# Layer two's later tiles of an expert: nested conditionals instead of nested counted loops on TensorE

## The diff under test

The branch for tiles of 32 rows, with its two nested loops, is deleted. Layer two then takes the code that layer one has: the second tile, the third tile and a body in one counted loop from the fourth on, each written out inside the condition of the one before. A tile in layer two is 64 gate and up matmuls, 2 transposes, 16 matmuls of `spread`, 32 down matmuls and 1 transpose. The first tile of each expert, all other engines and all transfers have the same code.

```diff
@@ -988,14 +988,6 @@
                     n = pe.value_load(more[0:1, bass.ds(e, 1)], min_val=0, max_val=MAXJ[l] - 1)
                     pe.wait_ge(gu_in[slot], 32 * use)
                     unit(slot, prev_slot, prev_use)
-                    if TILES[l] == 32:
-                        with pe.If(n > 0):
-                            with pe.Fori(0, (MAXJ[l] + 1) // 3) as o:
-                                with pe.If(o * 3 < n):
-                                    with pe.Fori(0, 3) as j:
-                                        with pe.If(o * 3 + j < n):
-                                            unit(slot, slot, use)
-                        return
                     with pe.If(n > 0):
                         unit(slot, slot, use)
                         with pe.If(n > 1):
                             unit(slot, slot, use)
                             with pe.If(n > 2):
                                 with pe.Fori(3, MAXJ[l]) as j:
                                     with pe.If(j < n + 1):
                                         unit(slot, slot, use)
```

## The program it belongs to

```python
def _grouped_moe(h, router_w, router_b, w_gate, w_up, w_down):
    gates = _route(h, router_w, router_b).astype(h.dtype)
    y = jnp.zeros_like(h)
    for e in range(N_EXPERTS):
        act = jax.nn.silu(h @ w_gate[e]) * (h @ w_up[e])
        y = y + gates[:, e:e + 1] * (act @ w_down[e])
    return y
```

## Where the time went without the edit

| | before |
|---|---|
| median of 3 runs | 1092.93 us (1092.12 to 1094.68) |
| the profiled execution, its own time | 1093.16 us |
| its span in the trace | 1091.2 us |
| mean granted TensorE clock | 0.903 |
| TensorE matmul busy | 877.3 us, 80% |
| TensorE on the chain that ended last | 61% |
| DMA on that chain | 22% |
| issue on that chain | 5% |

### Its profile

The page is one execution under the profiler, slowest core; times in us unless marked ns, Lnnn a source line. Parts: engine busy times, 40 slices in busy tenths (PEclk is TensorE's granted clock), DMA queues, the critical chain, the costliest instruction groups (busy, mean ns, idle before and its releaser), DMA issues.

```text
span 1091.2 us, 14974 instructions
## 1 busy us (share of the span) xinstructions
PE 877.3 (80%) x5691; PEld 395.4 (36%) x5692; DVE 403.6 (37%) x931; ACT 229.0 (21%) x457; POOL 195.1 (18%) x241
## 2 busy tenths in 40 slices
PE   3999999699408899999998189898947986565875
PEld 2543333244302233333332044465423543232443
DVE  1197878647401111211211233685341322111223
ACT  3154434421200000000000242476220000000001
POOL 0176767500040011111110500000011000000000
PEclk9899999899659899999999689899959988877998
DMA  9999775992775999758999824501396789999960
GB/s 360 345 369 413 284 294 203 411 415 111 308 279 193 420 405 419 287 186 352 402 422 435 308 91 174 211 21 31 145 364 229 292 309 408 408 409 408 407 259 38
DMA packets 68108, 322.66 MB, mean 296 GB/s; under 512 B 5039, under 2 KB 13279, under 8 KB 51550
## 3 DMA queue, kind: packets, MB, share of 16 engines
q1 hardware_dynamic: 54560, 278.41, 64.2%
q0 software_dynamic: 12992, 43.14, 10.4%
q10 hardware_dynamic: 510, 0.51, 0.2%
HBM read 299.94 MB, written 22.18 MB: 295 GB/s over the span
## 4 chain that ended last, share of the span: by engine, by line
PE 61%; DMA 22%; DVE 5%; issue 5%; ACT 4%; POOL 2%; SPq 1%; POOLq 0%; DVEq 0%; ACTq 0%
DMA W<-in_moe_w_up 19%; PE bank L915 16%; PE bank L839 10%; PE bank L876 8%; PE bank L927 7%; PE bank L1047 5%; PE bank L855 2%; PE bank L784 2%; PE bank L1079 2%; PE bank L1096 2%; PE bank L949 2%; POOL P L501 1%; POOL xs_d L528 1%; ACT W L746 1%; DMA P<-xs_d 1%
## 5 line engine op out<-in xcount | busy, mean ns | idle before, releaser
L915 PE MATMUL bank<-W,P 128*32 128x256 f32 (+1 forms) x2240 | 269.3, 494 | 74.9 <-DMA W<-in_moe_w_up 45.7
L915 PEld LDWEIGHTS bank<-W,P 128*32 128x32 f32 (+1 forms) x2240 | 104.4, 130 | 215.7 <-issue 189.3
L1335 DVE COPY P<-bank 128x256 f32<-128x256 f32 (+1 forms) x48 | 26.5, 553 | 318.0 <-PE bank L784 318.0
L927 PE MATMUL bank<-W,P 128*32 128x256 f32 (+1 forms) x1120 | 126.8, 450 | 0.6 <-DVE P L1351 0.6
L839 PE MATMUL bank<-W 128*128 128x512 f32 x256 | 114.0, 605 | 1.6 <-DVE W L1153 1.6
L501 POOL TENSOR_TENSOR P<-P,prod 128x512 f32<-128x512 f32 x80 | 101.8, 1272 | 51.9 <-ACT prod L629 41.4
L683 ACT ACTIVATE P<-bank 128x128 f32<-128x128 f32 (+1 forms) x46 | 15.1, 329 | 408.6 <-PE bank L915 408.6
L1188 DVE SCALAR_TENSOR_TENSOR bank<-vpad,par,bank 128x512 f32<-128x512 f32 x144 | 96.1, 749 | 0.0
L876 PE MATMUL bank<-W,P 128*128 128x512 f32 x192 | 85.4, 607 | 6.6 <-ACT P L645 5.9
L839 PEld LDWEIGHTS bank<-W 128*128 128x128 f32 x256 | 49.0, 194 | 65.9 <-issue 65.4
L784 PE MATMUL bank<-small,P 128*128 128x128 f32 x210 | 45.8, 309 | 30.6 <-DVE P L1341 28.0
(11 more groups left out here) (246 smaller groups left out, 786.9 us busy)
## 6 DMA issues: line engine op xcount, KB each, us to landing
W<-in_moe_w_gate SPq DMA_DIRECT2D x32, 2048.0 KB, 10.5
W<-in_moe_w_up SPq DMA_DIRECT2D x32, 2048.0 KB, 15.1
W<-in_moe_w_down SPq DMA_DIRECT2D x32, 2048.0 KB, 14.1
W<-in_w_mod SPq DMA_DIRECT2D x16, 2048.0 KB, 11.8
W<-in_w_mod SPq DMA_DIRECT2D x12, 1024.0 KB, 16.3
xs_d<-prod POOLq DMA_DIRECT2D x1, 8704.0 KB, 44.1
W<-in_conv_w_pw SPq DMA_DIRECT2D x8, 1024.0 KB, 13.4
P<-xs_d POOLq DMA_DIRECT2D x24, 256.0 KB, 7.1
```

What stands on the lines that cost most here:

```text
L915: last = nc.tensor.matmul(bank[0][TILES[l] * h:TILES[l] * (h + 1), 0:2 * F // g].rearrange("p (u f) -> p u f", u=2), xt[:, j, q, :], gu_w[ ...
L927: last = nc.tensor.matmul(bank[2][TILES[l] * h:TILES[l] * (h + 1), 0:D // g], ht[:, j, q, :], d_w[slot][:, n * q + j, h * D // g:(h + 1) * ...
L1335: V_.tensor_copy(XT[l].rearrange("p (j q t) -> p j q t", j=n, q=g), bank[4][:, 0:D // g].rearrange("p (j t q) -> p j q t", j=n, q=g)).then ...
```

## A guess before measuring

Layer two's expert stage was taken as bound by TensorE to about 876 us, weight loads to 1003 us, then TensorE again. 1093 - 8 (gaps and clock) + 2 (new code) = 1087 us, between 1080.0 and 1097.0.

## Measured

The edit cost 5.9% of the run time.

| | before | changed |
|---|---|---|
| median | 1093.81 us (1092.12 to 1096.82, 4 runs) | 1158.63 us (1156.70 to 1163.58, 4 runs) |
| ratio, 95% interval | | 1.0588 (1.0545 to 1.0630) |
| profiled execution, own time and span | 1093.16, 1091.2 us | 1163.58, 1161.7 us |
| mean granted TensorE clock | 0.903 | 0.869 |
| "issue" on the chain that ended last | 5% | 12% |

What follows compares the result with a forecast made beforehand.

Steps and rivals of the forecast that it cites:

- The gain: Layer two's last four experts: gaps between experts shrink to 1 to 1.5 us; 4.8 us of gaps, 3.1 us of clock.
- the tail: Layer two's expert stage after the load landing at 1003 us: four experts of two tiles each, to gain 8 us.
- 10 the most: Cap on the gain after 1003 us: last gate and up weights land near 1050 us, their matmuls start at 1060.
- What it adds is code ... I put 2 us more on the head.: Start of layer two's expert stage: five written tiles per expert instead of two, first-run code costs 2 us, delaying the weights.
- the head: Start of layer two's expert stage, TensorE on the chain from 823 to about 876 us; 2 us more expected.
- The rival named for the other side: Layer two's expert loop: jumps or larger loop fetch code anew, gaps 4 or 5 us, clock falls; 1100 us; slower 0.21.
- six boundaries: Three boundaries between experts at the start and three at the end of layer two's stage, each 1 to 2 us longer.

Runs made afterwards that it cites:

- unmoved kernel with seven written tiles: The change's nested conditionals with 7 written tiles in the expert loop instead of 12, no dead code ahead: 1113.39 us, ratio 1.0188 to the kernel before.
- the loop with eight written tiles: The change without its counted loop and every third expert's third tile: 1113.52 us, ratio 1.0162 to before; with 196 dead instructions ahead of the loop 1126.72 us.

## Review

### Why the prediction was wrong

**The cause of the loss.** The loop over three experts on TensorE grew from 1495 to 2890 instructions, from 5.8 to 11.3 blocks of 16 KB. In these runs TensorE keeps a loop that touches seven such blocks and fetches a larger one again in every pass. The trace has 81 instruction packets in place of 28, and one comes every 5 us in the steady part (19 packets in 95 us); before there is none in that part. In the profiled executions, which differ by 70.4 us, TensorE idles 44.8 us more in layer two's expert stage and runs its matmuls 19.1 us longer at a lower clock, together 63.9 us; the medians differ by 64.8 us. The proof is a kernel in nearly the change's form with seven written tiles in the loop in place of the change's twelve: where the loop touches eight blocks it takes 1113.4 us with 66 packets, and with 196 dead instructions ahead of it, so that the same loop touches seven, 1091.2 us with 31 packets.

**The gain: TensorE's gaps of 3.2, 2.8 and 2.75 us in the tail, which the prediction let the conditionals shorten to 1 to 1.5 us.** Right in mechanism, slightly too small in size. With the loops cut to two passes for two experts of three and a written tile for the third, and six written tiles as before, no gap called issue is left in the tail, its first matmuls after each stop take 3.66 us, and the kernel took 1085.4 us against 1095.0, ratio 0.9917 (0.9887 to 0.9948). From the first matmul of expert thirteen to the second tile of sixteen it took 54.7 us, where before took 63.9: 9.2 us, where the prediction had 8 us for the tail and called 10 the most. The last weights then set the pace, with waits of 1.73 and 1.34 us, inside which the time of the branches that are left is hidden; where one skipped pass did show, in the kernel with seven written tiles, it left 0.32 us. One flat loop of seven passes in place of three by three made the gaps 4.0 to 4.5 us, for six passes skipped behind a second tile instead of four, and the kernel 1107.6 us: a skipped pass costs about 0.65 us there. The change itself did not show the gain: its own gaps before experts fourteen, fifteen and sixteen are 13.90, 3.80 and 2.10 + 1.13 us, for its loop is fetched anew there too.

**"What it adds is code ... I put 2 us more on the head."** This is the step that failed. It took the new code as a cost paid once, in the first pass. It is paid in each of the five passes. The first gap of the loop is 7.4 us, where before stopped for 1.23 and 2.30 us; then come 11.0 us behind the third expert of each of the first three passes and 13.9 us behind that of the fourth, 2.8 to 3.4 and 5.6 to 6.3 us behind the first and second expert of the middle passes, and in the first four passes 3.65 to 4.45 us more in the middle of a tile of the third. Against the 2 us that were put down, the whole stage took 63.9 us more. The step also counted five written tiles per expert; there are four, and before two. What was known of before could be read otherwise. Its profile has 28 instruction packets of 16 KB, and 28 times 256 instructions are 7168, close to the 7539 of TensorE's whole program: everything was fetched about once, so the loops stayed inside. The next question was how much stays, and 12 tiles of about 240 instructions in layer two's loop are twice what had been seen to stay.

**Layer one as a model.** The change takes over the nested conditionals of layer one, and there TensorE has no issue gap from 440 to 700 us. But layer one's tile has half the matmuls: its loop of twelve written tiles is 1413 instructions, 5.5 blocks. The form was free there because it was small.

**The rival named for the other side.** For a slower kernel the prediction named this mechanism: the larger loop fetches anew, gaps grow and the clock falls. Its price was 1100 us, from 1 to 2 us at six boundaries. The gaps behind the two experts of three tiles went, but in each of the twelve boundaries after them there is one of 2.1 to 13.9 us, and the granted clock of the stage fell from 0.88 to 0.77; 64 matmuls last up to 6.5 us instead of 3.66. A mechanism that acts in each pass was priced as one that acts at the ends, and had a chance of 0.21.

**Rivals that fell.** It is not the length of the jumps: with before's short jumps and twelve written tiles, six of them never run, the kernel took 1231.7 us. It is not the conditionals by themselves: in a loop that is kept they took 1085.4 and 1091.2 us. It is only in part the crowding by weight traffic: with an eighth of the refills' bytes the change's gaps fell from 104.5 to 77.3 us.

**What stays open.** Whether the limit is seven blocks, or eight with one kept for the block ahead, was not tried by itself. The packets speak for the second: a loop that touches eight blocks fetches nine in each pass, and one that touches nine fetches ten. Open is also why the kernel with short jumps took 73 us more than the change, with as many written tiles, and why the loop with eight written tiles took 1113.5 us in one place and 1126.7 us in another with 67 and 68 packets.

### What to carry to other kernels

Before writing out a branch inside a loop, count the instructions of the whole enclosing loop on that engine, dead branches included, and compare with a loop that is known to stay: here 1687 instructions stayed in one place and not in another, and one never-run tile more or less was worth 10 us. Two signs in a profile mean that a loop does not fit. One is more instruction packets than the program is long: 81 packets are 20736 instructions, where the changed program has about 9400 (an estimate: the 7539 of before and 465 more for each of the four written experts). The other is a gap called "issue" in the middle of straight code in a later pass; in the first pass the kernel before has one too, of 2.30 us. Within the limit, fewer skipped loop passes do pay, if the gap is on the chain: 9.2 us in the tail here.

### What the runs showed of the hardware

- TensorE kept loops of up to 6.6 blocks that touch seven (28 to 31 packets in all) and none that touches eight (66 to 68) or more (72 to 88). The Trainium skill, in "Runtime: NRT & Kernel Launch", section "Instruction fetch mechanics", says that TensorE holds 128 KiB of instructions, refilled in blocks of 16 KiB. The packets of 16 KB agree with it; eight blocks would be 128 KiB, and the runs keep a loop that touches seven of them. A loop that touches eight fetches nine a pass, so one block beyond the loop seems to take a place as well.
- The same section says that fetches are mostly hidden, as the sequencer issues more slowly than blocks arrive. The changed kernel's trace agrees where code runs straight on: from 845.5 to 890.4 us, in the first pass, TensorE is busy for 44.83 of 44.9 us while 7 packets come in. It disagrees where tiles are skipped: from there on a block comes every 5 us or so, and gaps of 2 to 14 us stay.
- Code that is jumped over is fetched too: a tile that never runs took the eight-tile kernel from 67 packets to 72 and from 1113.5 to 1124.1 us.
- With less weight traffic the same fetches pass sooner: 19 packets in 95 us of steady running at 350 GB/s, 23 in 95 us at 68 GB/s with the refills cut to an eighth, and a pass of three experts took 44 us instead of 55.
- A skipped pass of a counted loop on TensorE lengthened the gap behind it by about 0.65 us: four passes 2.75 to 3.2 us, six 4.0 to 4.5; three 2.0 to 2.1, five 3.3. Behind one skipped pass, in the unmoved kernel with seven written tiles, it was 0.32 us.
- The granted clock was 0.77 over the stage of the change and 0.88 over that of before, both averages over stretches at the upper and the lower level (2.4 and 1.2 GHz). In the kernel before, the next 64 matmuls still took 3.66 us after gaps of 2.11 and 2.75 us, and 5.06 us after one of 2.81 us; after 3.2 us or more they took 5 to 6.5 us in most cases.
